# Two transfers of attention bias reordered, and retention state products cut into 64x64 head blocks, in a hybrid decoder layer on eight cores

## What was changed

In SyncE's program the transfer for head 3 moves ahead of the wait for the stored states, and that for head 4 ahead of the distance table's; both stood behind that table. GpSimd rounds its third of the table ahead of head 4's padding instead of head 3's. In `update` and in the state part of `retention` each 128x128 product of a pair of heads becomes two of 64x64, one for each head, the second on the other half of the array's columns and of the output's partitions.

```diff
+            load_bias(3)
             sp.wait_ge(mixr_ready, 2)
             sp.wait_ge(state_stored, 64)
+            load_bias(4)
             sp.dma_start(dist_s_in[:, :, :], A["c_dist_s"]).then_inc(ds_landed, 16)
-            load_bias(3)
-            load_bias(4)
...
             for h in range(NH):
-                if h == 3:
+                if h == 4:
                     pool.wait_ge(ds_landed, 16)
                     pool.tensor_copy(dist_s[:, ROUND_ON_POOL, :], dist_s_in[:, ROUND_ON_POOL, :]).then_inc(ds_ready, 1)
                 add_padding(h)
...
                 for p in range(NPAIR):
-                    mm = pe.matmul(bank[5][:, pair(p)], rk[:, t, pair(p)], rv[t % 2][:, pair(p)], start=(t, p) == (0, 0),
-                                   stop=(t, p) == (MATE - 1, NPAIR - 1))
+                    for r in range(2):
+                        d, o = slice(HD * r, HD * r + HD), slice(HD * (2 * p + r), HD * (2 * p + r + 1))
+                        mm = pe.matmul(bank[5][d, o], rk[:, t, o], rv[t % 2][:, o], start=(t, p) == (0, 0), stop=(t, p) == (MATE - 1, NPAIR - 1))
...
                         for b, (keys_of, values_of, _) in enumerate(within):
-                            mm = pe.matmul(bank[4][:, pair(p)], keys_of[:, pair(p)], values_of[:, pair(p)], start=(b == 0), stop=(b + 1 == len(within)))
+                            for r in range(2):
+                                d, o = slice(HD * r, HD * r + HD), slice(HD * (2 * p + r), HD * (2 * p + r + 1))
+                                mm = pe.matmul(bank[4][d, o], keys_of[:, o], values_of[:, o], start=(b == 0), stop=(b + 1 == len(within)))
```

## What the kernel has to compute

```python
def retention_chunk(S, q, k, v, log_g):          # per head: k, v are tokens x 64, S is 64x64
    ...
    S_new = (S * jnp.exp(C * log_g)[None, :, None, None]
             + jnp.einsum('bjhd,bjhe,jh->bhde', k, v, k_decay))
    return S_new, o

# attention, prompt: three dilated windows merged by their denominators, relative-position bias per head
s = jnp.einsum('bnqhd,bnkhd->bnhqk', qs, kb) + bias
p = jnp.exp(s - m[..., None])
# attention, decode: the same three windows over a cache of 2048 keys, with its own bias
s = jnp.einsum('bthd,btkhd->bthk', q, kg) + bias_k.T[None, None]
```

## The kernel as it stood

| | us |
|---|---|
| median of 3 runs | 413.13 |
| lowest run | 413.06 |
| profiled execution, its own time | 414.93 |
| its span, slowest core (core 0) | 413.1 |
| spans of cores 1 to 7 | 410.6, 408.0, 409.7, 412.8, 410.1, 409.4, 412.2 |
| mean granted clock, cores 0 and 7 | 0.984, 0.978 |

### Its profile

One profiled execution on the slowest core, in us unless ns is written; L12 is line 12 of the kernel. 1 busy time (PEld: TensorE's weight loads), 2 busy tenths in 40 slices (PEclk: granted clock), 3 DMA queues, 4 the chain that ended last, 5 costly groups with the idle time before them and its releaser, 6 DMA issues.

```text
span 413.1 us, 6564 instructions; the slowest of 8 cores (408.0 to 413.1 us)
## 1 busy us (share of the span) xinstructions
PE 395.3 (96%) x2792; PEld 352.8 (85%) x2792; DVE 146.6 (35%) x321; ACT 89.1 (22%) x176; POOL 69.9 (17%) x63
## 2 busy tenths in 40 slices
PE   5999999999999999999877999999999999999994
PEld 5788867888899999897654768998999999999993
DVE  2768879311215625434213223015322122200003
ACT  3656213000002520003413432225100000001110
POOL 1169447100021000330324100000000000000002
PEclk9999999999999999989996999999999999999998
DMA  7985119980088498808682455999999999916001
GB/s 190 284 253 170 52 48 322 178 166 5 0 303 254 147 285 140 197 1 205 172 202 66 149 197 164 322 327 329 339 343 345 340 338 334 336 31 252 2 2 54
DMA packets 24223, 80.99 MB, mean 196 GB/s; under 512 B 7518, under 2 KB 11742, under 8 KB 19865
## 3 DMA queue, kind: packets, MB, share of 16 engines
q1 hardware_dynamic: 24050, 80.44, 65.3%
q10 hardware_dynamic: 144, 0.14, 0.1%
HBM read 79.14 MB, written 9.76 MB: 215 GB/s over the span
## 4 chain that ended last, share of the span: by engine, by line
PE 58%; issue 30%; DMA 5%; DVE 2%; SPq 2%; ACT 1%; POOL 1%; POOLq 0%; ACTq 0%
PE psum L1410 33%; PE psum L1383 5%; PE psum L1623 4%; PE psum L1355 3%; DMA dist_s_in<-c_dist_s 2%; DMA state_s<-S_dec 2%; DMA w_raw<-w_in 1%; PE psum L1556 1%; PE psum L1523 1%; PE psum L1426 1%; PE psum L1478 1%; PE psum L1510 1%; PE psum L1537 1%; PE psum L1485 1%; SPq L645 1%
## 5 line engine op out<-in xcount | busy, mean ns | idle before, releaser
L1692 PE MATMUL psum<-h,gu 128*128 128x136 f32 x704 | 82.4, 280 | 0.1
L1692 PEld LDWEIGHTS psum<-h,gu 128*128 128x128 f32 x704 | 81.9, 190 | 0.4 <-issue 0.3
L1410 PE MATMUL psum<-w_hi,h_hi 128*128 128x512 f32 x160 | 66.8, 418 | 1.4 <-ACT av L868 1.4
L1410 PE MATMUL psum<-w_hi,h_lo 128*128 128x512 f32 x160 | 63.6, 397 | 0.0
L1410 PE MATMUL psum<-w_lo,h_hi 128*128 128x512 f32 x160 | 63.5, 397 | 0.0
L1704 PE MATMUL psum<-f_t,wd 128*128 128x136 f32 x352 | 40.9, 279 | 0.0
L1704 PEld LDWEIGHTS psum<-f_t,wd 128*128 128x128 f32 x352 | 40.8, 190 | 0.0
L845 ACT ACTIVATE w_hi<-w_raw,g_pre_mix_t 128x512 fp32r<-128x512 f32 x32 | 21.1, 714 | 79.6 <-DMA w_raw<-w_in 79.6
L1410 PEld LDWEIGHTS psum<-w_hi,h_hi 128*128 128x128 f32 x160 | 30.4, 190 | 8.5 <-ACT av L868 1.9
L1410 PEld LDWEIGHTS psum<-w_hi,h_lo 128*128 128x128 f32 x160 | 30.3, 189 | 7.3
L1410 PEld LDWEIGHTS psum<-w_lo,h_hi 128*128 128x128 f32 x160 | 30.5, 190 | 5.5
(11 more groups left out here) (217 smaller groups left out, 496.9 us busy)
## 6 DMA issues: line engine op xcount, KB each, us to landing
gu<-w_gu SPq DMA_DIRECT2D x22, 1024.0 KB, 18.3
wd<-w_down SPq DMA_DIRECT2D x8, 1408.0 KB, 22.2
w_raw<-w_in SPq DMA_DIRECT2D x15, 512.0 KB, 4.9
w_two<-w_in SPq DMA_DIRECT2D x6, 1024.0 KB, 7.6
wo<-w_out SPq DMA_DIRECT2D x8, 512.0 KB, 9.2
ks_sample<-cache_k SPq DMA_DIRECT2D x8, 510.0 KB, 13.8
vs_sample<-cache_v SPq DMA_DIRECT2D x8, 510.0 KB, 11.1
x_in<-x_win SPq DMA_DIRECT2D x7, 512.0 KB, 6.2
```

The costliest lines, as they stand in the source:

```text
L1410: mm = pe.matmul(out, x, w, start=(k, m) == (0, 0), stop=(k, m) == (KT - 1, len(terms) - 1))
L1692: mm = pe.matmul(gate_up_bank(i, n)[:, 0:NT], gu[n % len(gu)][:, i, k, :], h2[:, k, :], start=(k == 0), stop=(k == KT - 1))
```

## Forecast, written ahead of the run

TensorE, busy 96% of the span, was taken to bound the kernel. From 413.1 us, 3.8 for core 7's hole and 0.8 for the state products came off, giving 408.5 us, limited by core 7; range 405.3 to 411.3.

## Timing with the edit

The kernel now needs 1.2% less time.

The changed kernel took 408.88 us (median of 8 runs, 406.75 to 411.28) beside 413.1 us for the kernel before; the ratio is 0.9881, with a 95% interval of 0.9844 to 0.9919, so 4.9 us less. The profiled execution took 411.28 us by its own time.

What follows compares the result with a forecast made beforehand.

Steps and rivals of the forecast that it cites:

- The hole and its cause: AV stage, core 0: TensorE idles 5.17 us until 219.90, head 3's padding coming behind the distance table; reordering closes it.
- The wait that should come in its place: AV stage, core 0: VectorE and ScalarE round their table thirds ahead of copies freeing TensorE's banks, costing about 1 us.
- What closing the hole is worth: AV stage, core 0: about 8.5 us from idling and lowered clock, less about 1 us for a new wait.
- The last core: Core 7, ended at 412.2 us, has a smaller hole, can gain only about 3.8 us and becomes the slowest.
- The state products: State updates and closings: twice the instructions at about 0.05 us each, 0.8 us saved of roughly 8.3 us.
- The way to a slower kernel: State products: half-width loads do not overlap, cost 0.105 us each and double 8.3 us; kernel ends near 416.8 us.

## Review

### Why the prediction was right in its time and wrong in several of its steps

The time was forecast at 408.5 us and measured at 408.88. The main cause of the outcome is a hole that closed: TensorE's idle time at the transposes of head 3, ahead of the decode bias (3.4 us in the mean of the cores before, 0.3 after), went when the bias of head 3 was asked for, and padded, ahead of the distance table. With this reordering alone the mean core span, the mean over the eight cores, fell by 3.1 us (409.4 to 406.3) and the kernel took 0.9949 of the time before (0.9914 to 0.9984). The second part is the state products cut into halves that take turns: with them alone the mean core span fell by 1.7 us (interval 1.1 to 2.2), though the ratio of the times, 0.9975 (0.9941 to 1.0008), doesn't part it from no change. 3.1 and 1.7 make 4.8 us; the two together took 4.9 us off the time (by the ratio of 0.9881).

- **The hole and its cause: right.** The prediction traced TensorE's 5.17 us of idling on core 0, and the clock of 0.76 over 14 us behind it, to the padding of head 3 that GpSimd did behind the distance table. After the change the transfer for head 3 was asked for 2.6 us ahead of the table's (about 4 were counted), head 3 was padded at 203.69, eleven microseconds ahead of the table's rounding, and TensorE began that head's transposes at 214.65 without a wait.
- **The wait that should come in its place: there, but not on TensorE of core 0.** About 1 us was set aside for VectorE and ScalarE rounding the table ahead of their copies. ScalarE did stand 0.90 us for the table, and VectorE longer, yet TensorE was busy for all of 210 to 224 us on core 0. On other cores the wait for VectorE's copy was at most 1.1 us.
- **What closing the hole is worth: oversized for core 0.** The prediction gave that core 7.5 us; from the first scores to the decode bias it took 32.4 us before and 27.3 after, so 5.1. The rest, 2.4 us, went into a wait that was small before, for ScalarE to empty the first AV tiles behind the exponentials of heads 0 and 1: 1.4 us grew to 2.55, and the mean granted clock over the 14 us around it was 0.88 instead of 1.00, another 1.7 us by the prediction's own way of counting. TensorE now comes to this wait earlier, and the first bias doesn't come earlier by as much: its transfer was asked for at 186.29 instead of 188.92, yet GpSimd began its padding at 195.06 after the change and at 195.22 before. In the mean of the cores the wait grew from 1.1 to 1.7 us and the stretch fell from 29.6 to 25.9 us.
- **The last core: wrong.** The prediction let core 7 set the time, since its hole was only 2.1 us and closing it could gain 3.8. Core 7 did end late (408.8 us), but not for that reason: from the first scores to the decode bias it gained 1.1 us (28.0 to 26.9) and ahead of the scores 4.7, while it began its updates 2.5 us later (81.2 us instead of 78.7). And the last core changes from run to run: in the eight runs of the changed kernel it was 5, 2, 3, 1, 6, 3, 6 and 4. The two cores that came to the first scores last in that one execution had the smallest holes (core 7 at 198.3 us with 2.1, core 1 at 197.2 with 0.5; core 0 came at 194.6 and waited 5.2), so a small hole went with a late core rather than with a place on the chip. The sum also took core 7's gain from 413.1 us, which is the median time and core 0's span, and not from core 7's own 412.2. The mean of the cores is a steadier measure: the reordering is worth 3.1 us there, where the prediction put 3.8.
- **The state products: right direction, undersized.** The prediction counted 0.8 us, from twice the instructions at about 0.05 us each, and took that price, 0.056, from half-width products that stream 128 columns, as a sign that the halves overlap. It isn't one: with all pairs on one half and then on the other, the changed kernel's products, which stream 64 columns, took 0.056 us each as well, and an update 0.90, as before the change (0.89). With the halves taking turns an instruction took 0.61/16 = 0.038 us. The step that failed is this price. A second term was missing, with the other sign: each update in half-width products, and the prompt closing, cost TensorE about 0.2 us around it. The rows of the products themselves fell by 2.9 us, but the two instructions behind an update took 0.42 us instead of 0.22, and from one update to the next 6.60 us passed instead of 6.69. So TensorE saved 1.6 us (115.6 to 114.0 from the first update to the first scores, on cores that met no wait), twice the 0.8. With the halves not taking turns, that stretch took 116.6: without the turns the cut is a loss of 1.0 us. (The 0.89 us that the prediction gave to one pair of heads are those of all four pairs; its sums count them so.)
- **The way to a slower kernel: did not come, and was mis-added.** It put the half-width products at 0.105 us each and the kernel near 416.8 us. That adds 8.3 us to 408.5, which already holds the 0.8 saved; without them it is 417.6. They took 0.038 us each, and 0.056 where the halves don't take turns.
- **Why the sum held.** One term was too small by about 0.9 us (0.8 for 1.7), the other too large by 0.7 (3.8 for 3.1); they nearly cancel, and that is luck. By the ratio the gain is 4.9 us, by the prediction 4.6.

What stays open: why the first bias lands hardly earlier though it is asked for 2.6 us earlier, and what makes the 0.2 us around an update in half-width products. For these the trace shows that the update's first weight load starts with its first product (84.36 and 84.37 us on core 0), where before the change it ran 0.23 us ahead (83.90 and 84.13).

### What to carry to other kernels

A transfer that holds up the critical path by standing behind a large one in the same program is found in the timeline: read what the consumer on the next engine did in between, and whether that engine, too, does the large one's work first; both orders were changed here, since GpSimd in its old order would have stood before the table until 214.51 us with head 3's bias at hand at 203.69 (argued from the two programs; neither order was changed alone). Halving a product into blocks on the two halves of the array paid here only with neighbouring instructions alternating between the halves, so the inner loop goes over the halves; and each update so cut cost 0.2 us around it, so count from the start of one block to the start of the next, and not the block's own row. Size a gain on the mean of the cores, and not on the core that happened to end last in the one execution profiled.

### What the runs showed of the hardware beyond what was expected

Two 64-column halves that take turns don't reach twice the rate of one: 0.038 us an instruction against 0.056, a factor of 1.5; and about 0.2 us are lost around each update in such products, also without turns (6.88 us from update to update against 6.69 in full width, with the update's own row at 0.90 and 0.89). The cores of one program don't start evenly: the first update began between 76.2 and 81.2 us after the change, and on core 5, which began at 80.2 us, the delay lies in the first 36 us, where TensorE waited 2.18 us for GpSimd's low part of the activations and then had a mean granted clock of 0.79 from 28 to 36 us. Core 7, the last at 81.2 us, shows the same (2.4 us and 0.79); core 1, the first at 76.2, neither:

```profile
29.44 0.79 PE L1410 MATMUL psum<-w_hi,h_hi 128*128 128x512 f32 x1 [2.18 <-POOL h_lo L731]
...
28.00:36.00 8.00, 6.56 (x23) 5.30 (x24) 7.25 (x14) 6.87 (x9) 7.14 (x6) 0.79 0.47 160
```

(the timeline and the windows of core 5 after the change).
